# Turning the expert blocks' token rows two blocks ahead, from two buffers

## The chip, the cores and the metric
The kernel runs as one launch on one core of a Trainium2 chip. The metric is device time in microseconds (us) of the whole launch; lower is better. The engines are called by the names of the profile: PE (TensorE), DVE (VectorE), ACT (ScalarE), POOL (GpSimd), SP (the queue that issues most loads).

## The reference
All is float32, 1024 tokens of width 1024, through two transformer blocks. The first has a gated recurrence and attention as its mixer and then mixture 1; the second has a gated linear recurrence and pooling, and then mixture 2. The change touches only the two mixtures of experts:

```python
# mixture 1: 32 experts, 2 per token; mixture 2: 64 experts, 8 per token, and a shared expert
def block(rows, e):                       # rows that were routed to expert e
    return (silu(rows @ w_gate[e]) * (rows @ w_up[e])) @ w_down[e]     # 1024 -> 256 -> 1024
out[token] = sum over its experts of weight * block(row of token, expert)
```

## The kernel before
`dispatch` sorts the (token, expert) pairs by expert and pads each expert's list, so that a block has 128 rows: two lanes of 64 rows with an expert each in mixture 1 (`L` = 2), four lanes of 32 rows in mixture 2 (`L` = 4). `experts` then runs over the blocks; their number is known only on the chip. Three blocks are written out, the others run in a loop of four steps with a test before each. Every engine runs its own `step(i, turn, rounds)` and the engines meet at semaphores.

- SP loads each expert's weights (3 MB) into a ring of 5 (mixture 1) or 4 (mixture 2) places, as places come free.
- POOL (`gather`) copies the block's row numbers to `idx` and issues four indirect DMAs (`gather_quads`), one for each quarter of a row, into one of two buffers `xb`. In mixture 2 each row carries its expert weights too (`width` is larger). POOL also scatters finished rows of mixture 2 into the sums in DRAM, with addition (`scatter`, L1937 to L1942). Its order is gather(i+1), scatter(i-2), gather(i+2), and so on.
- DVE turns the gathered rows (`turn_x`, a transpose of 128 x 1024) into `x_t`, of which there is one: `work[:, 0]` in mixture 1, `more[:, 0]` in mixture 2. It stages the weights of all lanes but the first, from the ring to a place with a fixed address (`stage_gate_up` L2134, `stage_down` L2142), makes `hid` = silu x up, and copies the turned activations `h_ps` to `hid_t`.
- PE multiplies: gate and up (L1998 for lane 0, L2003 for the others, 8 pieces), then the down projection of the block before (`finish`, L2029 and L2034), then two transposes of `hid` (`turn_hidden`, L2014).
- ACT takes the silu (L2088). In mixture 2 it stages lane 1's weights (L2054, L2062) and reads the weight of each row for its lane's expert out of `xb` into `share` (`take_share`, L2071), which scales the copy of `y` (L2080). In mixture 1 it copies `y` unscaled (L2077) and issues its store.

The lane's expert is a number in SBUF. `value_load` reads it into a register of the engine's queue (TENSOR_LOAD in the trace, at L2126 on DVE and L2047, L2070 on ACT), and the address of the weights is worked out from it (FUSED_REGOPS). These run in the queue ahead of the engine, but not ahead of a wait that stands before them.

The order of DVE's work on block i, which the change alters, is in `step` of the vector engine: wait for the gate/up product of block i, turn the rows of i+1, first piece of i+1's staging, `hid`, the other pieces, `hid_t`, down weights of block i. The gather of block b waits until block b-2 is turned, and in mixture 2 until its shares are read.

## Time and profile before

| | us |
|---|---|
| median of 3 runs | 3459.66 |
| profiled execution | 3456.23 |
| span of its trace | 3454.5 |
| PE busy in the span | 3008.7 (87%) |
| DVE busy | 1850.5 (54%) |
| ACT busy | 1175.2 (34%) |
| POOL busy | 844.0 (24%) |

The span goes from the first to the last instruction. The table's busy times are sums over the whole program, which has stages with different limits. Mixture 1 lies between 1404 and 1716 us of the span, mixture 2 between 2417 and 3395. The mean granted TensorE clock of the execution was 0.943 of full.

### The profile page before, as it was taken

The page shows a single profiled execution, that of the slowest core. Times are in us where ns is not written, and L with a number is a line of the kernel's source. Part 1 is how long each engine was busy: PE and PEld are TensorE (multiplying, and loading weights), DVE is VectorE, ACT ScalarE, POOL GpSimd, SP SyncE. Part 2 cuts the span into 40 slices and gives each one's busy share as a digit, 9 for nine tenths or more (in the row PEclk, how much of TensorE's full clock was granted, in tenths as well). Part 3 has the DMA queues.
Part 4 walks back from the last instruction along what each step waited for, and adds up shares of the span by engine and source line. Part 5 has one row for each costly group of instructions (what it writes and reads, how often), then busy time and mean ns, then how long its engine had stood idle before and what let it go on. Part 6 is the DMA issues. An engine that isn't in the chain of part 4 may idle for free. (4 is left out here: it accounts for less than half of the span.)

```text
span 3454.5 us, 53892 instructions
## 1 busy us (share of the span) xinstructions
PE 3008.7 (87%) x17215; PEld 1422.8 (41%) x17216; DVE 1850.5 (54%) x2896; ACT 1175.2 (34%) x1672; POOL 844.0 (24%) x906
## 2 busy tenths in 40 slices
PE   8999989987999996689779998987888888888882
PEld 4444445544665444223257773444222222222220
DVE  3323234445775123445456773344677777777775
ACT  2222223343553001011133330211555555555554
POOL 1100000000000000455320000001566666666662
PEclk9999999997999997899979998999999999999996
DMA  6311021124131024699531002023778998898875
GB/s 231 113 70 42 0 85 49 52 70 95 50 86 62 25 87 166 266 416 417 223 137 37 24 27 100 34 102 119 256 240 292 342 358 281 298 301 277 296 230 175
DMA packets 188176, 564.41 MB, mean 163 GB/s; under 512 B 25341, under 2 KB 103777, under 8 KB 150913
## 3 DMA queue, kind: packets, MB, share of 16 engines
q1 hardware_dynamic: 146576, 425.10, 32.5%
q0 software_dynamic: 36528, 125.21, 13.5%
q10 hardware_dynamic: 4968, 12.74, 0.9%
q8 instruction: 63, 1.03, 0.1%
q14 instruction: 41, 0.33, 0.0%
HBM read 462.12 MB, written 100.86 MB: 163 GB/s over the span
## 5 line engine op out<-in xcount | busy, mean ns | idle before, releaser
L1998 PE MATMUL gu_ps<-w_gu,more 128*32 x1152 | 552.0, 636 | 90.3 <-DVE more L2134 44.7
L2003 PE MATMUL gu_ps<-second,more 128*32 128x512 f32 x1152 | 552.3, 636 | 0.0
L2003 PE MATMUL gu_ps<-h,more 128*32 128x512 f32 x1152 | 552.3, 636 | 0.0
L2003 PE MATMUL gu_ps<-more 128*32 128x512 f32 x1152 | 552.3, 636 | 0.0
L1467 POOL DMA_INDIRECT moe_xb<-token_rows,moe_idx x400 | 439.9, 1100 | 106.8 <-issue 93.2
L1561 POOL COPY moe_idx<-moe_slot_idx 128x4 int32<-128x4 int32 x4 | 0.6, 189 | 1814.8 <-DVE moe_slot_idx L1740 1814.8
L2029 PE MATMUL y_ps<-w_dn,hid_t 128*32 (+1 forms) x768 | 349.9, 599 | 12.2 <-issue 8.9
L2034 PE MATMUL y_ps<-h,hid_t 128*32 128x512 f32 (+1 forms) x768 | 349.9, 599 | 0.0
L362 PE MATMUL front<-second,wcol 128*128 128x512 f32 x768 | 332.1, 595 | 4.8 <-ACTq L68 2.4
L1998 PEld LDWEIGHTS gu_ps<-w_gu,more 128*32 128x32 f32 x1152 | 127.8, 116 | 437.4 <-issue 437.4
L2054 ACT ACTIVATE second<-w_gu 128x2048 f32 x146 | 271.1, 1904 | 101.2 <-issue 65.5
L2134 DVE COPY h<-w_gu 128x1024 f32 (+1 forms) x342 | 263.4, 771 | 61.2 <-SPq L1863 32.2
L2122 DVE STREAM_TRANSPOSE more<-moe_xb 128x1024 f32<-128x1024 f32 x73 | 151.1, 2070 | 218.2 <-PE gu_ps L2003 215.3
L2034 PE MATMUL y_ps<-second,hid_t 128*32 128x512 f32 x1152 | 262.7, 598 | 0.0
L362 PEld LDWEIGHTS front<-second,wcol 128*128 128x128 f32 x768 | 146.4, 191 | 189.7 <-issue 189.7
L2088 ACT ACTIVATE act_g<-gu_ps 128x256 f32<-128x256 f32 x96 | 36.8, 383 | 551.0 <-PE gu_ps L2003 551.0
L1998 PE MATMUL gu_ps<-w_gu,work 128*64 x384 | 174.5, 608 | 41.1 <-DVE work L2122 20.1
L2134 DVE COPY more<-w_gu 128x1024 f32 x292 | 201.7, 691 | 0.0
L2029 PEld LDWEIGHTS y_ps<-w_dn,hid_t 128*32 128x32 f32 (+1 forms) x768 | 90.3, 118 | 238.7 <-issue 238.7
L1942 POOL DMA_INDIRECT token_sums<-h,idx_y x71 | 177.6, 2502 | 11.9 <-issue 10.4
L2003 PE MATMUL gu_ps<-h,work 128*64 128x512 f32 x384 | 174.7, 609 | 0.0
L2062 ACT ACTIVATE second<-w_dn 128x2048 f32 x72 | 137.0, 1903 | 0.0
(487 smaller groups left out, 5740.1 us busy)
## 6 DMA issues: line engine op xcount, KB each, us to landing
w_gu<-in_w_gate_dram SPq DMA_DIRECT2D x96, 1024.0 KB, 11.6
w_gu<-in_w_up_dram SPq DMA_DIRECT2D x96, 1024.0 KB, 13.8
w_dn<-in_w_down_dram SPq DMA_DIRECT2D x96, 1024.0 KB, 11.2
wcol<-in_w_in_dram SPq DMA_DIRECT2D x12, 1024.0 KB, 5.0
qk_by_head<-stage SPq DMA_DIRECT2D x32, 384.0 KB, 3.8
qk<-qk_by_head SPq DMA_DIRECT2D x16, 768.0 KB
expert_rows<-h ACTq DMA_DIRECT2D x24, 512.0 KB, 2.6
w_gu<-in_w_in_dram SPq DMA_DIRECT2D x20, 512.0 KB, 4.4
```

Source lines behind the costliest of these rows:

```text
L362: last = nc.tensor.matmul(ps[:, slot, c, h * BANK:(h + 1) * BANK], wcol[:, k, kc, c * P:(c + 1) * P], G.u[:, kc, h * BANK:(h + 1) * BANK], ...
L1467: g.indirect_dma_start(G.xb[:, slot, a, :], None, pieces, bass.IndirectOffsetOnAxis(ap=G.idx[:, slot, a:a + 1], axis=0)).then_inc(G.xb_in[ ...
L1942: g.indirect_dma_start(out_d, bass.IndirectOffsetOnAxis(ap=idx_y[:, slot:slot + 1], axis=0), y[:, slot, :], None, compute_op=ALU.add).then ...
L1998: nc.tensor.matmul(gu_ps[0:SIZE, slot], x_t[:, c, 0:SIZE], w_gu[:, bass.ds(ws, 1), :, c, :].rearrange("p o g n -> p (o g) n"), start=c == ...
L2003: last = nc.tensor.matmul(gu_ps[at, slot], x_t[:, c, at], st_gu[a][:, :, c, :], start=c == 0, stop=c == C - 1)
L2029: nc.tensor.matmul(y_ps[0:SIZE, cs], hid_t[:, c, 0:SIZE], w_dn[:, bass.ds(ws, 1), c, cs].rearrange("p o n -> p (o n)"), start=c == 0, stop ...
L2034: last = nc.tensor.matmul(y_ps[at, cs], hid_t[:, c, at], st_dn[a][:, c, cs], start=c == 0, stop=c == FC - 1)
L2054: s.activation(st_gu[1][:, :, cs, :], w_gu[:, bass.ds(ws, 1), :, cs, :].rearrange("p o g c n -> p (o g) c n"), ACT.Copy).then_inc(act_g_st ...
L2062: s.activation(st_dn[1].rearrange("p c n -> p (c n)"), w_dn[:, bass.ds(e % W, 1)].rearrange("p o c n -> p (o c n)"), ACT.Copy).then_inc(ac ...
L2088: s.activation(act_g[:], gu_ps[:, slot, 0, :], ACT.Silu).then_inc(silu_done, 1)
L2122: d.transpose(x_t.rearrange("p c (a j) -> p a c j", j=QUARTER), xb[:, slot, :, 0:SUB].rearrange("p a (i c) -> p a c i", c=C)).then_inc(x_r ...
L2134: d.tensor_copy(st_gu[a][:, :, cs, :], w_gu[:, bass.ds(ws, 1), :, cs, :].rearrange("p o g c n -> p (o g) c n")).then_inc(g_staged, 1)
```

## The change
- `x_t` becomes a list of two: in mixture 1 `work` grows from one row buffer to two; in mixture 2 the second is `spent`, the place that held the routing scores and the mask `G.m`, which nobody needs any more by then. PE reads `x_t[slot]`.
- DVE turns the rows of block i+2 at the end of its work on block i, after `stage_down(i)`, where it waits for the gather of block i+2. The rows of blocks 0 and 1 are turned ahead of the loop. The turn of i+1 at the head of the step is gone.
- The copy of `h_ps` to `hid_t` moves from DVE to ACT. It stands behind `stage_gate_up(i + 1)` and ahead of `take_share(i + 1)` and the copy of `y`; ACT waits there for the transposes (`h_turned`).
- `xb` has `lanes // 2` buffers (`XB`): two in mixture 2 as before, one in mixture 1. The gather of block b waits for `x_ready` of `b + 1 - XB`: in mixture 2 that is still block b-2 turned, in mixture 1 it is now block b-1. `dispatch` gathers one block ahead in mixture 1 instead of two.

```diff
 def gather_quads(g, G, rows_d, slot):
-        g.indirect_dma_start(G.xb[:, slot, a, :], None, pieces, bass.IndirectOffsetOnAxis(
+        g.indirect_dma_start(G.xb[:, slot % G.xb.shape[1], a, :], None, pieces, bass.IndirectOffsetOnAxis(
...
-            for b in range(2):
+            for b in range(G.xb.shape[1]):
                 gather_quads(g, G, rows_d, b)
...
-            x_t = work[:, 0].rearrange("p (c n) -> p c n", c=C)
+            x_t = [rows.rearrange("p (c n) -> p c n", c=C) for rows in (work[:, 0], work[:, 1])]
...
-            x_t = more[:, 0].rearrange("p (c n) -> p c n", c=C)
+            x_t = [rows.rearrange("p (c n) -> p c n", c=C) for rows in (more[:, 0], spent)]
...
             def gather(b, slot):
-                pool.wait_ge(x_ready, b - 1)
+                pool.wait_ge(x_ready, b + 1 - XB)
                 if not by_slot:
-                    pool.wait_ge(share_ready, b - 1)
+                    pool.wait_ge(share_ready, b + 1 - XB)
...
-            for i in range(1, 4):
+            for i in range(XB - 1, 4):
                 gather(i + 1, (i + 1) % 2)
...
             # ACT, step
                 if ON_ACT:
                     stage_gate_up(i + 1)
+                a.wait_ge(h_turned, i + 1)
+                s.activation(hid_t[:], h_ps, ACT.Copy).then_inc(h_ready, 1)
                 if not by_slot:
                     take_share(i + 1, (turn + 1) % 4,
...
             # DVE, step
                 v.wait_ge(gu_ready, i + 1)
-                v.wait_ge(x_in[1 - slot], (i + 1) // 2 * 64 + 64 if isinstance(i, int) else rounds * 4 + 128)
-                turn_x(1 - slot)
                 stage_gate_up(i + 1, (0,))
                 v.wait_ge(silu_done, i + 1)
                 d.tensor_tensor(hid[:], act_g[:], gu_ps[:, slot, 1, :], ALU.mult).then_inc(hid_ready, 1)
                 stage_gate_up(i + 1, range(1, PIECES))
-                v.wait_ge(h_turned, i + 1)
-                d.tensor_copy(hid_t[:], h_ps).then_inc(h_ready, 1)
                 stage_down(i)
+                v.wait_ge(x_in[slot], i // 2 * 64 + 128 if isinstance(i, int) else rounds * 4 + (128 + 64 * (1 - slot)))
+                turn_x(slot)
 
             stage_gate_up(0, range(PIECES))
-            v.wait_ge(x_in[0], 64)
-            turn_x(0)
+            for b in range(2):
+                v.wait_ge(x_in[b], 64)
+                turn_x(b)
...
-    G.xb = sb(f"moe_xb{E}", [P, 2, QUADS, width])
+    G.xb = sb(f"moe_xb{E}", [P, lanes // 2, QUADS, width])
...
-            with nc.sbuf_tensor("work_1", [P, 1, D], F32) as work:
+            with nc.sbuf_tensor("work_1", [P, 2, D], F32) as work:
...
-            scores = moe.enter_context(nc.sbuf_tensor("logits_2", [P, T, E2], F32))
+            spent = moe.enter_context(nc.sbuf_tensor("scores_mask", [P, 2, T * E2], F32))
+            scores, G.m = [spent[:, i].rearrange("p (t e) -> p t e", e=E2) for i in range(2)]
```

## Rows read from the trace of the kernel before
**Rows 1.** Busy time by stretch: mixture 1 (from its first turn) and mixture 2.
```profile
core 0: us, PE busy (x) PEld busy (x) DVE busy (x) ACT busy (x) POOL busy (x), PEclk, DMA share, GB/s
1404.00:1716.00 312.00, 271.23 (x1200) 92.20 (x1200) 151.53 (x146) 33.78 (x48) 156.24 (x144) 0.97 0.87 352
2417.00:3395.00 978.00, 834.62 (x7032) 254.54 (x7028) 720.43 (x936) 553.55 (x647) 616.96 (x643) 0.95 0.85 282
```
**Rows 2.** The same view, start of one gate/up product in mixture 2.
```profile
2829.60:2833.00 3.40, 3.37 (x16) 0.80 (x20) 3.40 (x6) 2.31 (x2) 2.35 (x3) 0.51 1.03 414
```
**Rows 3.** Timeline of one block of mixture 2: start, duration, engine, line, operation.
```profile
2798.02 2.06 DVE L2122 STREAM_TRANSPOSE more<-moe_xb 128x1024 f32<-128x1024 f32 x1 [2.07 <-PE gu_ps L2003]
...
2800.00 0.70 DVE L2134 COPY h<-w_gu 128x1024 f32 x1
...
2801.22 0.41 DVE L2152 TENSOR_TENSOR hid<-act_g,gu_ps 128x256 f32<-128x256 f32 x1
...
2801.69 0.50 PE L2014 MATMUL h_ps<-ident,hid 128*128 128x128 f32 x2 [0.30 <-DVE hid L2152]
...
2803.13 0.61 PE L1998 MATMUL gu_ps<-w_gu,more 128*32 x1 [0.94 <-ACT second L2054]
...
2803.47 1.12 ACT L2080 ACTIVATE h<-y_ps,share 128x1024 f32<-128x1024 f32 x1
...
2804.77 0.24 POOL L1937 COPY idx_y<-moe_slot_row 128x1 int32 x1 [3.25 <-ACT h L2080]
...
2809.17 1.02 POOL L1467 DMA_INDIRECT moe_xb<-token_rows,moe_idx  x1
...
2810.39 2.07 DVE L2122 STREAM_TRANSPOSE more<-moe_xb 128x1024 f32<-128x1024 f32 x1 [2.22 <-PE gu_ps L2003]
```
**Rows 4.** DVE's register reads (min/median/max ns), then timeline and chain of another block.
```profile
L2126 DVEq TENSOR_LOAD <-moe_blk_e x339: 297/306/1650, 1400.5 to 3383.6; - x170
...
2822.95 1.01 POOL L1467 DMA_INDIRECT moe_xb<-token_rows,moe_idx  x1
...
2825.99 0.69 DVE L2134 COPY h<-w_gu 128x1024 f32 x1 [1.01 <-issue]
...
2829.63 1.05 PE gu_ps L1998
```
**Rows 5.** Waits of mixture 2 by engine and releaser: total us, times, longest.
```profile
DVE h L2134 <- issue: 27.2, 54, 1.1
...
DVE more L2122 <- DMA moe_xb<-token_rows,moe_idx: 2.9, 1, 2.9
```
**Rows 6.** Chain through the block of rows 3: two of ACT's reads for the shares.
```profile
2799.86 0.27 ACTq L2070
...
2800.57 0.28 ACTq L2070
```
**Rows 7.** Timeline of mixture 1: POOL and DVE, at its head, at 1543 and at 1580 us.
```profile
1410.48 0.95 POOL L1467 DMA_INDIRECT moe_xb<-token_rows,moe_idx  x1 [0.30 <-issue]
...
1543.44 1.23 DVE L2134 COPY h<-w_gu 128x2048 f32 x1 [3.55 <-SPq L1863]
...
1579.62 2.03 DVE L2122 STREAM_TRANSPOSE work<-moe_xb 128x1024 f32<-128x1024 f32 x1 [5.87 <-PE gu_ps L2003]
...
1583.22 2.76 POOL L1467 DMA_INDIRECT moe_xb<-token_rows,moe_idx  x1
...
1584.63 1.23 DVE L2142 COPY h<-w_dn 128x2048 f32 x1
...
1588.79 0.95 POOL L1467 DMA_INDIRECT moe_xb<-token_rows,moe_idx  x1 [0.30 <-issue]
...
1591.61 2.03 DVE L2122 STREAM_TRANSPOSE work<-moe_xb 128x1024 f32<-128x1024 f32 x1 [5.75 <-PE gu_ps L2003]
```
**Rows 8.** Gather issues to landing, 1443 to 1675 and from 1675; DMA, 1440 to 1680 us.
```profile
DMA to landing us min/median/max: 6.2/6.8/8.9
...
DMA to landing us min/median/max: 2.8/2.8/6.4
...
DMA packets 17472, 99.83 MB, mean 416 GB/s; under 512 B 2798, under 2 KB 2798, under 8 KB 7780
```

More of the change, by code:

```diff
@@ L1795, in expert_state, with experts @@
     G.wd_v = wd_d.rearrange("l e (p c) n -> (l e) p (c n)", c=FC)
-def experts(nc, G, E, NB, W, rows_d, out_d, loaded, stage, work, by_slot=False, more=None, then=()):
+def experts(nc, G, E, NB, W, rows_d, out_d, loaded, stage, work, by_slot=False, more=None, spent=None, then=()):
     ph = phase(nc)
@@ L1812, in experts @@
         xb, idx, mark = G.xb, G.idx, G.mark
+        XB = xb.shape[1]
         act_g = ph.sb("act_g", [P, F_EXP])
@@ L1920, in gather @@
             def gather(b, slot):
-                pool.wait_ge(x_ready, b - 1)
+                pool.wait_ge(x_ready, b + 1 - XB)
                 if not by_slot:
-                    pool.wait_ge(share_ready, b - 1)
+                    pool.wait_ge(share_ready, b + 1 - XB)
                 g.tensor_copy(idx[:, slot, :], G.slot_idx[:, bass.ds(b, 1), :].rearrange("p o a -> p (o a)")).then_inc(
                     idx_ready, 1)
-                pool.wait_ge(idx_ready, 2 * b - 3)
+                pool.wait_ge(idx_ready, 2 * b + (1 - 2 * XB))
                 g.tensor_tensor(mark[:, slot:slot + 1], G.tok[:, 0:1], G.tok[:, 0:1], ALU.add).then_inc(idx_ready, 1)
@@ L1976, in _ @@
             if not by_slot:
-                pool.wait_ge(x_ready, n + 1)
+                pool.wait_ge(x_ready, n + 2)
                 pool.wait_ge(share_ready, n + 1)
@@ L1997, in step @@
                         pe.wait_ge(act_g_staged, 2 * i + (c * 2 // C + 1))
-                    nc.tensor.matmul(gu_ps[0:SIZE, slot], x_t[:, c, 0:SIZE],
+                    nc.tensor.matmul(gu_ps[0:SIZE, slot], x_t[slot][:, c, 0:SIZE],
                                      w_gu[:, bass.ds(ws, 1), :, c, :].rearrange("p o g n -> p (o g) n"),
@@ L2002, in step @@
                         at = slice(a * SIZE, (a + 1) * SIZE)
-                        last = nc.tensor.matmul(gu_ps[at, slot], x_t[:, c, at], st_gu[a][:, :, c, :],
+                        last = nc.tensor.matmul(gu_ps[at, slot], x_t[slot][:, c, at], st_gu[a][:, :, c, :],
                                                 start=c == 0, stop=c == C - 1)
@@ L2070, in take_share @@
                     e = a.value_load(G.blk_e[0:1, k, bass.ds(b, 1)], min_val=0, max_val=E - 1)
-                    last = s.activation(share[at, turn:turn + 1], xb[at, turn % 2, k, bass.ds(e + SUB, 1)], ACT.Copy)
+                    last = s.activation(share[at, turn:turn + 1], xb[at, turn % XB, k, bass.ds(e + SUB, 1)], ACT.Copy)
                 last.then_inc(share_ready, 1)
@@ L2121, in turn_x @@
             def turn_x(slot):
-                d.transpose(x_t.rearrange("p c (a j) -> p a c j", j=QUARTER),
-                            xb[:, slot, :, 0:SUB].rearrange("p a (i c) -> p a c i", c=C)).then_inc(x_ready, 1)
+                d.transpose(x_t[slot].rearrange("p c (a j) -> p a c j", j=QUARTER),
+                            xb[:, slot % XB, :, 0:SUB].rearrange("p a (i c) -> p a c i", c=C)).then_inc(x_ready, 1)
             def stage_gate_up(b, pieces):
@@ L2170, in moe_state @@
     G.w = w[:].rearrange("p (t k) -> p t k", k=K)
-    G.m = sb(f"moe_m{E}", [P, T, E])[:]
+    if lanes == 2:
+        G.m = sb(f"moe_m{E}", [P, T, E])[:]
     G.slot_idx = sb(f"moe_slot_idx{E}", [P, NB + 5, QUADS], I32)[:]
@@ L2980, in program @@
             with nc.sbuf_tensor("more_2", [P, 5, D], F32) as more:
-                experts(nc, G, E2, NB2, W2, rows2_d, sum_d, W_EARLY, first[:], second[:], more=more[:], then=[
+                experts(nc, G, E2, NB2, W2, rows2_d, sum_d, W_EARLY, first[:], second[:], more=more[:],
+                        spent=spent[:].rearrange("p i n -> p (i n)"), then=[
                         (ln[:, 0], A["ln2_g_2"]), (ln[:, 1], A["ln2_b_2"])])
```

## The prediction
> **What bounds the kernel now.** I read the busy times of the two mixtures of experts first, then one block of each as a timeline, and last the chain of waits and what each wait sums to. Mixture 1 lasts 312 us (24 block steps, near 12.1 us each in its even middle), mixture 2 978 us (71 steps from the end of one gate/up product to the next, 13.6 us each on average) [rows 1]. Nothing outside these 1290 us of a 3454.5 us span is touched by what matters here. The reader is to see in [rows 1] that TensorE is busy 87% and 85% of the two stages, that DVE has half of mixture 1 free and a quarter of mixture 2, and that the granted clock in mixture 2 is 0.95 on average: a mean between its two levels, 2.4 and 1.2 GHz. [Rows 2] is the start of one product right after a gap, at 0.51: the lower level. So about a tenth of mixture 2 runs at half clock.
>
> One block of mixture 2 is in [rows 3], with 2798.02 (the end of a gate/up product) as zero. DVE turns the next block's rows: 2.06 us. Its first staging copy starts at 1.98, the second at 2.61, `hid` at 3.20; TensorE, done with the down projection by 3.4, starts to turn `hid` at 3.67, and its next gate/up product starts at 5.11. The next turn comes at 12.37, so the step is about 12.3 us. So the path from one product to the next is turn, two copies, `hid`, transposes, and some 0.9 us of TensorE's own register work. The diff takes the first link out. The question is what stood beside it.
>
> **Part 1: the turn leaves the head of DVE's block.** Before a copy can be issued DVE's queue must read two expert numbers and do arithmetic on them, and it does that while the transpose runs. In [rows 4] such a read takes 0.306 us (median) and up to 1.65 us. In the fast block the first copy starts at 1.98 us, 0.08 before the transpose is over, so reads and arithmetic are done by then too: I take 1.95 us for them, against 2.06 for the transpose. Both begin when the gate/up product ends, before and after the change, because the wait for the product stands ahead of the reads in the queue. The first staging copy therefore moves by 0.0 to 0.2 us. That the reads, not the transpose, often end last is in [rows 4] too: the first copy at 2825.99 comes 1.01 us after the transpose ended, for "issue", and TensorE's next product starts at 2829.63, 6.7 us after the last one ended at 2822.95 or so (the gather's first issue stands at the same moment), against 5.1 in the fast block. In the waits, DVE's copies stood idle for "issue" 27.2 us over 54 times [rows 5]. My value is 0.05 us a step, 71 steps: **-4 us** (bounds 0 and 71 x 0.2 = -14 us).
>
> The turn goes behind the down-projection copies. DVE was idle 2.22 us there in this fast block [rows 3] and the 2.07 us transpose takes its place; the `hid_t` copy (0.4 us, like `hid`'s) leaves DVE, which gives room. If the room is too small, the turn runs past the end of the product by a few tenths, still under the 1.95 us of reads. The cover is gone only when the rows land after the product ended, the same point as now. That gather wait happened once, 2.9 us [rows 5]. The staging copies of the next block, and through them TensorE, are what is queued behind it.
>
> **Part 2: ACT copies `hid_t`.** The copy itself I put at 0.4 us, as DVE's operation of the same shape on `hid` takes 0.41 [rows 3], and nobody needs it before the next down projection, 8 us later. What costs is the new wait for the transposes. Behind it in ACT's queue are the four share reads, the copy of `y`, and the staging of the down weights. Now the expert numbers for the shares are read ahead, while two staging copies run: [rows 6] shows reads at 2799.86 and 2800.57, 0.71 us apart, long before the `y` copy at 2803.47. After the change they start only when the transposes are done (4.2 us), take four times 0.7 = 2.8 us, and `y` starts at about 7.5 us instead of 5.45 [rows 3]. ACT still ends near 10.5 of 12.3 us, so TensorE does not wait for it. But GpSimd does: it waited 3.25 us for `y` [rows 3], then issues the scatter of sums and the next gather. Both move by 2 us, less what the end of DVE's copies gives back; the gather that started at 11.15 will start at 12.3 to 13.2, around the start of the following block. Rows then land about 1 to 2 us later. Most blocks have more than that in hand; for a handful in the busy middle (the one wait of now among them) I put 1 us each, **+6 us** (0 to +25).
>
> **Part 3: one gather buffer in mixture 1.** This is the term that decides. With one buffer the gather of block b cannot start before the turn of block b-1 is issued and over, and the turn of block b cannot start before that gather has landed. So turn and gather form a loop with one block in it, and the step can't be shorter than it. From [rows 7]: turn at 1579.62, first gather issue at 1583.22, fourth at 1588.79, 9.17 us from the start. The first issue takes 2.76 us there and ends at 1585.98, as DVE's last copy ends at 1585.86; at the head of the stage, which [rows 1] cuts at the first turn's start (1404.00), DVE is idle and the fourth issue stands at 1410.48, 6.48 us after. From issue to landing it takes 6.8 us while weights stream (76 issues), 2.8 us behind the last weights [rows 8]. The loop is thus
> - 9.17 + 6.8 = 16.0 us, copies in the way and weights streaming (as now);
> - 6.48 + 6.8 = 13.3 us, weights only;
> - 9.17 + 2.8 = 12.0 us, copies only; 6.48 + 2.8 = 9.3 us, neither.
>
> The present step is 12.0 to 12.1 us (1579.62 to 1591.61, [rows 7]). Today each gather has two steps for it, and a landing 13.9 us after its buffer came free (16.0 less the turn) costs nothing. DMA carries 416 GB/s without a gap through most of the stage [rows 8], so the loop begins at 13.3 to 16. It then eases: a step longer than 12 us leaves DMA air, as the bytes per block are the same, and at 14 us the load falls to 12/14, so that some landings come near 2.8. Against that, a turn that starts late sits right before DVE's copies, and the first issue is blocked each time. I take 14.0 us, nearest to the mean of 16.0, 13.3 and 12.0, for the blocks between the first two and the end of the weights, 21 blocks: 21 x 1.9 = **+40 us** (21 x 0 to 21 x 3.9 = 0 to +82). TensorE's extra idle time will lower its clock in some blocks, which is beside the loop and not added. One stall for weights, 3.55 us [rows 7], goes, as the weights get ahead: **-5 us** with what hung on it. The head of the stage costs nothing: the second block's fourth issue would be at 1410.48 as the third's is now, with 2.8 us to landing, and its turn would end at 1415.3, about when the first product does.
>
> The Trainium skill (Trainium Kernel Development and Optimization, section Best Practices) says to double-buffer so that DMA overlaps with compute; that speaks against this part, and by that rule alone the whole loop is exposed, at most the +82 above. The skill's page "SBUF — State Buffer" (section SBUF: two separate sides) says that a gather issued by GpSimd stalls while DVE makes a copy in its two-port mode. The trace agrees: 2.76 us against 0.95 us for the same issue [rows 7]. It is the reason why a turn late in the step is worse than one early in it.
>
> In mixture 1 ACT's `y` copy moves by 1 us for the new wait and nothing waits for it. Moved memory (`spent`, `G.m`) costs nothing: no instruction is added. Mixture 2's two turns ahead of the loop add 2.07 us to DVE while TensorE does its first block.
>
> **The sum.** -4 + 6 + 40 - 5 = +37 us. The profiled execution took 3456.2 us, 1.7 above its span and 3.4 below the median of the runs, 3459.7; on the median this gives **3497 us**, +1.1%. About 2% is what a measurement of this kernel can tell from no change.
>
> **The rivals.**
> *The register reads come free, and mixture 2 drops to its fast step.* The block in [rows 3] takes 12.3 us; long reads make the gap 1.6 us longer, 13.9, and half clock in the 3.4 us of [rows 2] costs 1.7 more, 15.6. The long reads of [rows 4] begin with the gather's first issue at 2822.95, just behind the scatter; that they wait for one of the two is my reading. Part 2 moves both by 1 to 2 us. If that is enough to put them behind the reads, every step is 12.3: 71 x (13.6 - 12.3) = -92 us, and with mixture 1 at +35 the time is 3403. For it: the order in queue. Against it: my estimate puts the gather 0.1 to 0.9 us after the product's end, still on the second read.
> *The loop in mixture 1 fits.* If gathers of a longer step land in 2.8 us, the loop is 12.0 us and nothing is lost: 3459.7 - 4 + 6 - 5 = 3457. Against it: DMA at 416 GB/s at the start.
> *The loop stays as long as today's row (slower by more than 2%).* Place: DVE's wait for `x_in` at the end of a block of mixture 1, price 16.0 - 12.1 = 3.9 us a block, +82 us: 3539. It decides from the point at which the turn starts after the product's end, because then copies and weights are both in the way again, and the step can't get back. For it: each single term is a row of now. The same sign comes from mixture 2 if the shifted scatter meets the reads in every block: 14.3 us, an estimate a third of the way from the mean of 13.6 to 15.6, +50.
> *The edit does nothing for the path it is aimed at.* This is inside my forecast: the reads hide the turn.
>
> **How the numbers follow.** Forecast (mixture 1 at +20 to +60, mixture 2 within 20 of now) 0.42; mixture 2 fast 0.14; loop fits 0.18; loop at full length or reads met every block 0.26. Faster than 3390 needs the fast mixture 2 and the fitting loop together: 0.07. Slower than 3529 takes the last case: 0.25. Between: 0.68. The range runs from 3400, the fast mixture 2 with the loop paid, to 3550, the full loop and a little more.
>
> **What would show it.** Mixture 1: DVE's transpose waits for the DMA of `moe_xb` at nearly every block, 1 to 4 us, and the stage lasts 330 to 370 us instead of 312. Mixture 2: first copy still 2.0 us after the product in fast blocks and 3 in slow ones; share activations 0.7 us apart; GpSimd's scatter starting 2 us later. I am wrong if mixture 1 keeps its 312 us, or if mixture 2 changes by more than 20 us; then the reads' lengths are to be looked at first, and the granted clock beside them.

## The result and the profile after

The changed kernel takes 3513.2 us (median of 4 runs, 3505.9 to 3517.7) against 3459.7 for the kernel before (median of 3; a fourth run of it took 7999.7 us and is left out of the comparison): ratio 1.0151, 95% interval 1.0126 to 1.0176. It is slower by 1.5%. Its profiled execution took 3516.4 us, span 3514.6, clock 0.940.

Where the 60 us between the two spans (3514.6 - 3454.5) lie is read from ACT's silu, one per block, at the end of its gate/up product. The groups of that operation in each mixture, the kernel before first (count, min/median/max in ns, first and last start in us), then the same two rows of the changed kernel:

```profile
L2088 ACT ACTIVATE act_g<-gu_ps x24: 383/383/384, 1415.1 to 1701.5; 128x256 f32<-128x256 f32 x24
L2088 ACT ACTIVATE act_g<-gu_ps x72: 383/383/385, 2425.5 to 3379.8; 128x256 f32<-128x256 f32 x72
```
```profile
L2089 ACT ACTIVATE act_g<-gu_ps x24: 383/383/384, 1411.2 to 1747.7; 128x256 f32<-128x256 f32 x24
L2089 ACT ACTIVATE act_g<-gu_ps x72: 383/383/384, 2470.4 to 3441.8; 128x256 f32<-128x256 f32 x72
```

Mixture 1 went from 286.4 to 336.5 us (23 steps, 12.45 to 14.63 each), **+50.1**. Mixture 2 went from 954.3 to 971.4 us (71 steps, 13.44 to 13.68), **+17.1**. The first silu is 3.9 us earlier, and the rest (between the mixtures 724.0 to 722.7, the tail 74.6 to 72.8) gives 3 us back. Below, the end of a gate/up product is always the start of this silu.

These are single executions. Two of the kernels below (m1_old, m1_two) run mixture 2 exactly as the changed kernel does, and there it took 974.8 and 965.4 us. So the +17.1 stands for something between +11 and +20, and a difference in mixture 2 of less than some 10 us is not shown by one execution. The four kernels with the changed kernel's mixture 1 (it, no_scatter, plain_scatter and swap_only) took 336.5 to 339.9 us there; the +50 is far outside of that.

*Mixture 1* answers to [rows 7]. DVE and POOL, two timelines of one turn-gather-turn round (start, duration, engine, line, operation, idle before and what ended it):

```profile
1453.23 2.01 DVE L2125 STREAM_TRANSPOSE work<-moe_xb 128x1024 f32<-128x1024 f32 x1 [11.72 <-DMA moe_xb<-token_rows,moe_idx]
1455.17 1.18 DVE L2137 COPY h<-w_gu 128x2048 f32 x1
...
1469.00 2.03 DVE L2125 STREAM_TRANSPOSE work<-moe_xb 128x1024 f32<-128x1024 f32 x1 [10.05 <-DMA moe_xb<-token_rows,moe_idx]
```
```profile
1455.44 0.96 POOL L1926 COPY moe_idx<-moe_slot_idx 128x4 int32 x1 [10.05 <-DVE work L2125]
...
1456.81 2.27 POOL L1467 DMA_INDIRECT moe_xb<-token_rows,moe_idx  x1
...
1461.88 0.95 POOL L1467 DMA_INDIRECT moe_xb<-token_rows,moe_idx  x1 [0.30 <-issue]
```

The loop is whole here: the turn at 1453.23 frees the one buffer, POOL's first issue follows 3.58 us later and its fourth 8.65, and the next turn starts when the rows have landed, 15.77 us after the last. The first issue takes 2.27 us beside DVE's copies, the others 0.95. And the turn stands ahead of the next block's copies (1455.17), so the whole block is late with it. Summed over the mixture:

```profile
DVE work L2125 <- DMA moe_xb<-token_rows,moe_idx: 206.0, 24, 12.4
```

The 24 turns of this stretch all waited for the rows, 206 us in total, 8.6 on average (the prediction had put 1 to 4 us); most of that is time in which DVE had nothing else to do, so this is no price. The price is the step.

*Mixture 2* answers to [rows 3, 4]. The chain of waits at the start of the product that began after a slow gap, the ACT, DVE and POOL timelines of the same block:

```profile
2820.71 0.91 DVEq L2129
2822.02 0.72 DVEq L2129
2826.46 0.63 DVE h L2137
2827.16 1.06 PE gu_ps L1999
```
```profile
2820.06 2.06 DVE L2125 STREAM_TRANSPOSE scores_mask<-moe_xb 128x1024 f32<-128x1024 f32 x1 [1.98 <-DMA moe_xb<-token_rows,moe_idx]
2823.38 0.76 DVE L2137 COPY h<-w_gu 128x1024 f32 x1 [1.26 <-issue]
```
```profile
2818.54 1.65 POOL L1943 DMA_INDIRECT token_sums<-h,idx_y  x1
...
2820.82 1.01 POOL L1467 DMA_INDIRECT moe_xb<-token_rows,moe_idx  x1
```
```profile
2826.51 0.20 ACT L2072 ACTIVATE share<-moe_xb 32x1 f32 x1 [0.33 <-issue]
2827.16 0.20 ACT L2072 ACTIVATE share<-moe_xb 32x1 f32 x1 [0.44 <-issue]
...
2828.89 1.11 ACT L2081 ACTIVATE h<-y_ps,share 128x1024 f32<-128x1024 f32 x1
```

The product ended at 2820.59. DVE's two reads of expert numbers take 0.91 and 0.72 us instead of 0.31 each, so the first copy starts 2.79 us after the product (1.80 in a quick block, one that nothing disturbs), and TensorE's product 6.57 after. TensorE's first piece, 1.06 us long, is at the lower clock (granted clock 0.50 from 2827.2 to 2830.0); at full clock the first piece takes 0.61, as in [rows 3]. ACT's share activations come one by one behind `hid_t`, and `y` starts 8.3 us after the product, 7.15 in a quick block, where [rows 3] had 5.45. Over the mixture, DVE's reads longer than 0.5 us went from 45 to 94, and blocks whose first copy starts more than 2.4 us after the product from 27 to 54 of 71. The reads of L2129 in the changed kernel (count, min/median/max in ns):

```profile
L2129 DVEq TENSOR_LOAD <-moe_blk_e x284: 297/311/1633, 2470.4 to 3428.9; - x142
```

The gap between products grew from 5.70 to 6.08 us on average (+27 us). The products themselves were shorter in this execution, 7.67 to 7.53 (-10): 18 instead of 26 of them lasted over 8 us, partly at the lower clock. That second number is not firm: m1_old and m1_two, with the same mixture 2, had 28 and 15 such products.

### The profile page after: what moved, and what is told of

Its sections match the earlier page's. It is cut to its first block and busy times, and to the rows that moved or that the text cites. A ratio compares the mean times of both kernels' runs of the same rounds, so it can differ in the third digit from the quotient of the medians.

```text
span 3514.6 us, 53911 instructions
## 1 busy us (share of the span) xinstructions
PE 3017.9 (86%) x17215; PEld 1423.1 (40%) x17216; DVE 1823.9 (52%) x2802; ACT 1212.8 (35%) x1768; POOL 761.8 (22%) x908
## 3 DMA queue, kind: packets, MB, share of 16 engines
q0 software_dynamic: 36528, 125.21, 13.6%
q8 instruction: 63, 1.03, 0.1%
## 5 line engine op out<-in xcount | busy, mean ns | idle before, releaser
L1999 PE MATMUL gu_ps<-w_gu,scores_mask 128*32 x576 | 278.8, 641 | 41.9 <-DVE more L2137 26.6
L1999 PE MATMUL gu_ps<-w_gu,more 128*32 x576 | 263.0, 611 | 48.7 <-DVE more L2125 16.3
L2004 PE MATMUL gu_ps<-second,scores_mask 128*32 128x512 f32 x576 | 278.9, 641 | 0.0
L2004 PE MATMUL gu_ps<-h,scores_mask 128*32 128x512 f32 x576 | 278.9, 641 | 0.0
L2004 PE MATMUL gu_ps<-more,scores_mask 128*32 128x512 f32 x576 | 278.8, 641 | 0.0
L2004 PE MATMUL gu_ps<-second,more 128*32 128x512 f32 x576 | 263.1, 611 | 0.0
L2004 PE MATMUL gu_ps<-h,more 128*32 128x512 f32 x576 | 263.1, 611 | 0.0
L2004 PE MATMUL gu_ps<-more 128*32 128x512 f32 x576 | 263.1, 611 | 0.0
L1999 PE MATMUL gu_ps<-w_gu,work 128*64 x384 | 195.3, 668 | 32.4 <-DVE h L2137 16.2
L2004 PE MATMUL gu_ps<-h,work 128*64 128x512 f32 x384 | 195.4, 668 | 0.0
```

What stands on the lines that cost most here:

```text
L1999: nc.tensor.matmul(gu_ps[0:SIZE, slot], x_t[slot][:, c, 0:SIZE], w_gu[:, bass.ds(ws, 1), :, c, :].rearrange("p o g n -> p (o g) n"), start ...
L2004: last = nc.tensor.matmul(gu_ps[at, slot], x_t[slot][:, c, at], st_gu[a][:, :, c, :], start=c == 0, stop=c == C - 1)
```

## The experiments

All are edits of the changed kernel except one. "M1" and "M2" are the times from the first to the last silu of each mixture in the profiled execution; long reads are DVE's register reads over 0.5 us between 2430 us and the end of M2. Each ratio is to runs of the kernel before that were made beside the kernel in question; their medians lay between 3459.4 and 3466.4 us, so that medians of two kernels compare to within some 7 us only.

| kernel | median us | ratio to before (95%) | M1 | M2 | long reads |
|---|---|---|---|---|---|
| before | 3459.4 to 3466.4 | 1 | 286.4 | 954.3 | 45 |
| changed | 3513.2 | 1.0151 (1.0126 to 1.0176) | 336.5 | 971.4 | 94 |
| m1_old | 3473.9 | 1.0039 (1.0026 to 1.0051) | 286.9 | 974.8 | 88 |
| m1_two | 3466.9 | 1.0017 (1.0005 to 1.0028) | 286.8 | 965.4 | 97 |
| reads_ahead | 3448.0 | 0.9969 (0.9958 to 0.9980) | 333.3 | 907.9 | 48 |
| act_late | 3506.9 | 1.0141 (1.0123 to 1.0159) | 332.7 | 964.9 | 32 |
| dve_h | 3500.2 | 1.0114 (1.0089 to 1.0139) | 331.0 | 959.1 | 52 |
| no_scatter | 3421.0 (1 run) | | 339.9 | 871.6 | 0 |
| plain_scatter | 3454.2 (1 run) | | 338.5 | 907.5 | 53 |
| before_reads | 3407.9 | 0.9841 (0.9816 to 0.9865) | 288.8 | 901.3 | 46 |
| swap_only | 3416.9 | 0.9852 (0.9829 to 0.9875) | 339.6 | 871.5 | 2 |
| best | 3382.9 | 0.9779 (0.9755 to 0.9803) | 283.3 | 880.4 | 61 |
| best_g | 3305.5 | 0.9547 (0.9524 to 0.9570) | 283.9 | 811.7 | 5 |
| best_gpe | 3302.2 | 0.9531 (0.9511 to 0.9550) | 283.5 | 804.8 | 13 |

**m1_old: mixture 1 as before, but for ACT's copy.**

```diff
-    G.xb = sb(f"moe_xb{E}", [P, lanes // 2, QUADS, width])
+    G.xb = sb(f"moe_xb{E}", [P, 2, QUADS, width])
...
                 v.wait_ge(gu_ready, i + 1)
+                if by_slot:
+                    v.wait_ge(x_in[1 - slot], ...)
+                    turn_x(1 - slot)
                 stage_gate_up(i + 1, (0,))
...                                      # in mixture 1 no turn at the end of the step
```


> Mixture 1 alone goes back to two gather buffers, one set of turned rows and the turn at the head of DVE's block; ACT still copies hid_t in both mixtures and mixture 2 is as in the changed kernel. From the first to the last silu mixture 1 took 286.4 us before and 336.5 after, +50.1 of the +56 us between the medians. Theory (the turn and the gather form a loop through the one buffer): these 50 us go, minus about 1 us because the third gather comes back into the head of the stage; 3513 - 50 + 3 = 3463 to 3467 us, DVE's transpose of mixture 1 waits for no DMA. Rival (ACT's new wait in mixture 1 makes the down weights late): mixture 1 stays near 336 us and the time near 3513.

M1 is 286.9 us, 0.5 from before, with ACT's wait still in it. So the loop through the one buffer (with the turn's new place) is all of the +50, and ACT's wait costs mixture 1 nothing. The median is 7 us above the top of my interval. M2 took 3.4 us more than in the changed kernel's profiled run, with the same code; the rest I can't place.

**m1_two: turn two ahead in mixture 1, with two gather buffers.**

```diff
+    G.xb = sb(f"moe_xb{E}", [P, 2, QUADS, width])
...
-            x_t = [... for rows in (work[:, 0], work[:, 1])]
+            x_t = [... for rows in (work[:, 0], stage[:, 7])]      # y has one buffer, stage[:, 6]
```


> Mixture 1 keeps the turn two blocks ahead at the end of DVE's block but has two gather buffers again (the room comes from a single buffer for y there, whose next copy waits for the store before). Theory (loop through the one buffer): the waits of 1 to 6 us for the rows go. What the turn costs at the head of the block would then be seen too: steps of the changed kernel's mixture 1 in which no wait stood took 10.9 to 11.7 us against 12.0 to 12.1 before, so 23 steps of 11.2 give 258 us, 78 less: 3435; if the weights' DMA becomes the bound, which was at 416 GB/s without a gap, 12.0 us a step stay: 276 us, 60 less: 3453. Rival (the turn two blocks ahead costs by its place, as it stands before the next block's copies, not by the buffer): some waits of 1 us stay, 3480 to 3513.

This separates the buffer from the turn's place: no turn waits for rows any more. What then happens is the most instructive thing in mixture 1. Quick steps are 11.2 us against 12.1 before, and the total is 286.8, the same as before. The windows (length, busy us and count of PE, PEld, DVE, ACT, POOL, granted clock, DMA share, GB/s) and the wait that ended the longest stall:

```profile
1426.00:1506.00 80.00, 76.99 (x354) 26.57 (x352) 41.08 (x35) 11.78 (x21) 29.74 (x42) 1.00 1.00 403
1506.00:1526.00 20.00, 12.48 (x50) 3.95 (x48) 5.77 (x5) 1.68 (x3) 5.14 (x8) 0.83 1.01 417
1591.00:1670.00 79.00, 76.28 (x350) 26.33 (x348) 40.99 (x35) 11.77 (x21) 27.75 (x41) 1.00 1.02 414
```
```profile
1515.06 1.23 DVE L2142 COPY h<-w_gu 128x2048 f32 x1 [12.98 <-SPq L1864]
```

The DMA share is 1.00 to 1.02 in quick stretch and stall alike. Seven steps at 10.9 to 12.1 us use up the weights that were ahead, then DVE stands until an expert's weights land; four such steps (20.3, 16.2, 15.0, 18.5 us) pay back all that the quick ones gained. The kernel before had the same share, 1.01, from 1440 to 1680 us. So mixture 1 is bound by its weights at about 12.45 us a step, and the turn at the head cost nothing there. (The kernels at the end of this section, with quick steps of 10.9 us, come to 283.3 to 283.9 us, 3 less.) My 3453, the DMA case, was nearer than 3435, but 14 us too low, as I had taken 12.0 for 12.45.

**reads_ahead: DVE reads the next expert numbers ahead of the wait.**

```diff
+                es = numbers(i + 1)          # the value_loads of stage_gate_up
                 v.wait_ge(gu_ready, i + 1)
-                stage_gate_up(i + 1, (0,))
+                stage_gate_up(i + 1, (0,), es)
```


> The changed kernel with one move: DVE reads the next block's two expert numbers before it waits for the gate/up product, not after it. Theory (the reads now set when the first staging copy starts: 1.8 us after the product's end in quick blocks, 2.81 on average): the first copy starts 0.3 to 0.8 us after it, hid is done before TensorE's down projection ends (3.4 us), and the gap between products, 6.08 us on average, goes to down projection, transposes and TensorE's own reads: 3.4 + 1.45 = 4.85. That is 1.2 x 71 = 87 us less in mixture 2, and little in mixture 1, whose loop stays: about 3426 (3400 to 3450). Rival (the gather's landing or the turn takes the reads' place at once): a gain under 20 us, 3495 to 3513, with DVE's transpose waiting for the DMA in most blocks of mixture 2.

-65 us, 63.5 of them in M2. In an undisturbed block the first copy starts 0.33 us after the product, `hid` is done before the down projection, and the step is 10.87 us, below anything in either kernel. So the reads set the head of the block once the turn had left it. But the average step is 12.79, not lower, for the next thing stands right behind:

```profile
DVE more L2125 <- DMA moe_xb<-token_rows,moe_idx: 63.4, 27, 5.3
DVE scores_mask L2125 <- DMA moe_xb<-token_rows,moe_idx: 51.9, 25, 4.7
```

In the window from 2470 to 3360 us, 52 turns wait for their rows. In 45 blocks the turn ends behind the product's end, in 29 of them by more than 1.8 us; in the changed kernel it is 19 and 2. My rival's mechanism, the landing of the rows, is what took part of the 87 us that I expected; 65 came.

**act_late: `hid_t` on ACT, behind the shares. dve_h: `hid_t` back on DVE,** behind the gate/up staging copies, as before. The first of the two:

```diff
-                a.wait_ge(h_turned, i + 1)
-                s.activation(hid_t[:], h_ps, ACT.Copy).then_inc(h_ready, 1)
                 if not by_slot:
                     take_share(i + 1, ...)
+                a.wait_ge(h_turned, i + 1)
+                s.activation(hid_t[:], h_ps, ACT.Copy).then_inc(h_ready, 1)
```


> The changed kernel with one move: ACT makes its copy of hid_t behind the activations that take in the shares, so that its reads run ahead of the wait again. Theory (the later scatter and gather meet DVE's two reads in more blocks: first copy more than 2.4 us after the product in 54 of 71 steps against 27 before): y starts near 5.9 us instead of 7.2 to 8.6, scatter and gather follow 1.5 us earlier, first copies come back to a mean of 2.3 to 2.5 us, mixture 2 is 15 to 30 us shorter: 3483 to 3498. Rival (ACT's place does nothing, the two traces differ in mixture 2 by clock and chance): 3505 to 3518.

> The changed kernel with part 2 undone: DVE copies hid_t again, behind its second staging copy, and ACT has no wait for the transposes. Theory (the copy on ACT starts y 2 us later and with it scatter and gather, which is what mixture 2 lost): y starts near 5.4 us after the product, the first copy comes back to 2.3 us on average, mixture 2 is 10 to 25 us shorter: 3488 to 3503. The kernel with the copy later on ACT had the first copy at 2.32 us and still gained only 6.5 us in mixture 2, as more products began at half clock (34 against 18). Rival (that again: the reads' gain is given back by the clock): 3503 to 3513. Third (DVE is late with the turn for want of the 0.4 us): slower than 3513, with DVE's transpose behind the product's end in more blocks.

With either, long reads fall from 94 to 32 and 52, `y` starts at 6.3 and 5.7 us on average instead of 8.2, and the first copy at 2.32 and 2.40 us instead of 2.81: the later scatter was what put more reads beside it. The three executions of the changed mixture 2 (94, 88 and 97 long reads, first copy at 2.81, 2.66 and 2.78 us) leave no doubt of that. Of the 0.4 to 0.5 us a step, some 30 us, only 6.5 and 12.3 us reach M2's length, as products longer than 8 us are 34 and 30 here, against 18 in the changed kernel's execution and 28 and 15 in the two others with its mixture 2. Which products start at the lower clock stays open.

In time, act_late shows no gain: 1.0141 and 1.0151 are well within each other's intervals, and 964.9 is the M2 of m1_two. dve_h is 13 us faster by the ratios, with an uncertainty of 12, and its M2 is 12.3 us shorter. So part 2 accounts for about 12 of mixture 2's 17 us, and the 12 is barely resolved. What is left, part 1 alone, is +5 and not resolved at all.

**no_scatter and plain_scatter: which of two neighbours holds the reads.** [Rows 4] left open whether the long reads wait for the scatter or for the gather.

```diff
-                g.indirect_dma_start(out_d, ..., y[:, slot, :], None, compute_op=ALU.add).then_inc(y_out[slot], 16)
+                pool.wait_ge(idx_y_ready, 2 * b + 2)                                   # no_scatter
+                pool.sem_inc(y_out[slot], 16)                                          # no_scatter
+                g.indirect_dma_start(out_d, ..., y[:, slot, :], None).then_inc(y_out[slot], 16)   # plain_scatter
```


> The changed kernel, with the addition of each block's rows to the sums in DRAM left out in mixture 2 (all but the last block), so the output lacks them; GpSimd keeps its waits and its index work, only the one DMA per block is missing. Theory (the scatter's data, which land while DVE reads the expert numbers, make the reads long): hardly any read of DVE in mixture 2 lasts over 0.5 us, the first copy starts 1.8 us after the product in nearly every block instead of 2.81 on average, and the gather starts 1.65 us earlier as well. Mixture 2 then takes about 12.2 us a step, 100 us less: 3410. Rival (the gather's issues make them long): reads of 0.6 to 1.6 us stay, now at the end of the block before or at its start, wherever the gather's first issue stands; mixture 2 changes by less than 40 us: 3475 to 3513.

> The changed kernel with the scatter of mixture 2 as plain writes: the rows replace those in DRAM and are not added to them, so the sums are incomplete. The same instruction, packets and bytes without the addition. Theory (scatter data as such): nothing changes, 3505 to 3518, reads over 0.5 us about as many. Rival (the addition, whose 4096-byte packets took 0.45 to 0.78 us beside the reads and 0.33 elsewhere): reads fall to 0.3 us and mixture 2 loses 50 to 100 us: 3413 to 3463.

DVE's reads in mixture 2, counted with min/median/max in ns, without the scatter and with a plain one:

```profile
L2129 DVEq TENSOR_LOAD <-moe_blk_e x288: 298/304/321, 2474.4 to 3348.7; - x144
```
```profile
L2129 DVEq TENSOR_LOAD <-moe_blk_e x276: 297/305/1322, 2470.2 to 3341.6; - x138
```

Without the scatter no read of DVE or ACT is longer than 0.33 us, and M2 is 99.8 us shorter: without the scatter the gather's issues hold up no read. The addition matters too: as plain writes there are still 53 long reads, but what they have above 0.31 us sums to 17 us, not 69. Neither of my two answers for plain_scatter was whole: 64 us of the 100 hang on the addition, the rest on the data. Both kernels leave out part of the output and ran once. (The packet times in the last answer come from single stretches; over the whole mixture the median 4096-byte packet beside a long read takes 0.33 us, as elsewhere.)

The trace of the changed kernel says the same more sharply. Of DVE's 434 reads in mixture 2, 97 begin 2.05 to 3.75 us after a scatter's issue starts, and 92 of them are long; of the other 337, two are.

**before_reads: the kernel before, with the reads ahead.** Same edit as above, ahead of the two waits; the turn stays at the head.

> The kernel before with one move: DVE reads the next block's two expert numbers before it waits for the gate/up product; the turn stays at the head of its block, and nothing else of the change is in. In the changed kernel the same move gave 65 us. Theory (turn and reads stand side by side at the head, so each alone hides the other): the turn's 2.06 us stay ahead of the first copy, only the long reads' excess goes: first copy at 2.05 us in nearly every block instead of 2.46 on average, 0.4 x 71 = 29 us and some clock: 3425 to 3440 against 3461. Rival (the reads alone are the bound, the turn never was): as much as in the changed kernel, 65 us: 3396. Rival (the long reads just move to another place in the block and hit the same): 3455 to 3465.

-54 us, far more than the 20 to 36 expected. Its quick step is 12.2 us (12.3 before): the turn is still there. But only 3 blocks start late and 8 products run long at the lower clock (27 and 26 before). I had priced the excess of the reads at 29 us, and "some clock" at nothing to speak of: the gaps gave 71 x (5.70 - 5.37) = 23 us, the products 71 x (7.67 - 7.26) = 29 us. So 54 us could be had in the kernel before by the place of two reads alone, without the change. And with the reads ahead, the change as it is gives mixture 2 nothing more: 907.9 us in reads_ahead, whose quick step is 1.3 us shorter, against 901.3 here. What the quick step gains there is lost to rows that come late.

**swap_only: the gather ahead of the scatter.** One place in POOL's order, in mixture 2, and one gather more ahead of the loop.

```diff
-                    gather(i + 1, 1 - u % 2)
+                    gather(i + 1 + early, (u + 1 + early) % 2)        # early = 1 in mixture 2
                     if not by_slot:
                         scatter(i - 2, u % 2, ...)
```


> The changed kernel with one edit: in mixture 2 GpSimd issues each gather ahead of the scatter that stood before it. DVE's reads, ACT's copy of hid_t and mixture 1 stay as in the changed kernel. Theory (the scatter's additions land while DVE reads the expert numbers, which is what makes the reads long; with the gather first the scatter is issued 4 to 7 us after the product): reads over 0.5 us fall from 94 to under 15 as in the kernel that also reads ahead, the first copy starts 1.8 us after the product, mixture 2 goes to the 12.3 us a step of the kernel without scatter, 100 us less: 3413 (3400 to 3430). Rival (reading ahead is what gets the reads away from the scatter, the order of the gather only brings the rows earlier, which are in time here anyway): 3490 to 3513.

3416.9, -96 us from one edit (-103 by the ratios), and M2 to within 0.1 us of the kernel without a scatter; the theory held. Some 72 us of it are shorter gaps (6.08 to 5.07 us), 28 shorter products. POOL's and DVE's timelines around a product's end at 2701.81, and DVE's reads over the mixture:

```profile
2700.32 0.96 POOL L1467 DMA_INDIRECT moe_xb<-token_rows,moe_idx  x1 [0.30 <-issue]
2701.58 0.95 POOL L1467 DMA_INDIRECT moe_xb<-token_rows,moe_idx  x1 [0.30 <-issue]
2702.83 0.95 POOL L1467 DMA_INDIRECT moe_xb<-token_rows,moe_idx  x1 [0.30 <-issue]
...
2706.26 2.05 POOL L1943 DMA_INDIRECT token_sums<-h,idx_y  x1 [1.31 <-issue]
```
```profile
2699.04 2.06 DVE L2128 STREAM_TRANSPOSE more<-moe_xb 128x1024 f32<-128x1024 f32 x1
2703.61 0.69 DVE L2140 COPY h<-w_gu 128x1024 f32 x1 [2.51 <-issue]
```
```profile
L2132 DVEq TENSOR_LOAD <-moe_blk_e x288: 297/305/344, 2470.3 to 3344.4; - x144
```

Three gather issues stand around the product's end, right beside the reads, and the copy starts 1.80 us after it. From 2470 us on no read of this line takes over 0.344: the gather does not disturb them. The scatter is 4.4 us behind the product, out of the way. And the turn at 2699.04 is over 0.7 us before the product ends, with rows that came in time.

**best, best_g, best_gpe: put together.** best is m1_two, reads_ahead and act_late; best_g adds swap_only; best_gpe also moves TensorE's transposes of `hid` behind its read of the expert number.

> Three edits together on the changed kernel: two gather buffers again in mixture 1 (gave 46 us), DVE's reads ahead of the wait for the product (gave 65 us), ACT's copy of hid_t behind the shares (gave 6 us). Theory (mixture 1 and mixture 2 are separate, and the last two edits meet in the landing of the rows, which the reads-ahead kernel waited for, 115 us in all in the two rows of DVE's transpose): gains add, and with the gather 1.5 us earlier some of those waits go: 3513 - 46 - 65 - 6 = 3396, less 0 to 40: 3356 to 3396. Rival (with scatter and reads both moved they meet again at the end of DVE's block, and the turn is late): 3396 to 3420, no better than the kernel before with its reads ahead (3408).

> The same three edits, and in mixture 2 GpSimd issues each gather one place earlier in its order, ahead of a scatter which waits for y (one more gather in front, rows of one more unused block gathered at the end). Theory (the turn two blocks ahead needs its rows a block earlier, and the scatter, which stands before the gather in GpSimd's queue, holds that gather until 12.5 us after the product though buffer and shares are free at 7): the gather starts near 7.5 us instead of 12 to 13, rows land before DVE is done with its copies, the steps of mixture 2 are the undisturbed 10.9 to 11.4 us wherever weights are there: 71 x 11.6 = 824 us against 971 in the changed kernel, with mixture 1 back at 287: 3513 - 147 - 46 = 3320 (3290 to 3360). Rival (DMA: mixture 2 already has a DMA share of 0.89 at 12.8 us a step, so weights stall it at 11.4 and more on uneven blocks): 3350 to 3390.

> The fastest kernel so far (3305) with TensorE's transposes of hid moved behind its own read of the next block's expert number. Theory (TensorE reads its number between the transposes and the next product, and that read lies on the path): in its undisturbed steps of 10.87 us the transposes start at 3.30 and the product at 3.73; at most the 0.1 to 0.3 us between go, 71 x 0.2 = 14 us: 3291. Rival (TensorE's queue runs ahead and the read is already hidden): 3298 to 3310, the steps stay at 10.87.

3382.9, 3305.5 and 3302.2: best and best_g as in their theories, best_gpe as in its rival. The second and third are 4.5% and 4.7% under the kernel before; between them no difference is shown, as their intervals overlap. best still had late blocks (22 of 71 with the first copy over 2.4 us behind the product), and its mixture 2 is no shorter than that of swap_only with its one edit; best_g has 1 late block. What is left is seen in the window of mixture 2 of best_gpe:

```profile
2410.00:3225.00 815.00, 783.61 (x7014) 242.61 (x7010) 703.99 (x857) 575.18 (x711) 602.01 (x637) 1.00 0.96 337
```

TensorE is busy 96% of the time at full clock and the DMA share is 0.96: the gather again waits in places (27 and 25 turns, 2.3 us at most), and the quick step stays at 10.87.

## Why the prediction was right, and where it was not

The forecast was 3497 in 3400 to 3550, slower with the loop in mixture 1 as the deciding term. The measured 3513.2 is in the range and on that side. The range is wide: the kernel before and the prices of all three rivals (3403, 3457, 3539) lie in it too, so the total alone says little for the mechanism. What bears it out is mixture 1, measured apart. Term by term:

- **Part 3, the loop (+40, 0 to +82): right, 10 too small.** The loop stands in the trace as put together from [rows 7, 8]: 15.77 us in the round shown, against 16.0 for the loaded case. The average step was 14.63, I took 14.0; and the step to compare with was 12.45, not 12.1. m1_old shows that this is all of mixture 1's loss. The Trainium skill (Trainium Kernel Development and Optimization, section Best Practices) has the rule to double-buffer so that DMA runs beside compute. The runs agree: giving up the second buffer cost 50 us.
- **The stall for weights (-5): wrong.** I took [rows 7]'s 3.55 us as something that a slower loop frees. It was the mark of the real bound: mixture 1 waits for its weights in sum, at about 12.45 us a step, as m1_two shows. The consequence was missed as well: no edit to the head of a block could have gained more than some 3 us in mixture 1.
- **Part 1, the turn leaves the head (-4, 0 to -14): mechanism right, size not shown.** The first copy comes 1.80 us after the product in quick blocks (1.95 forecast), and the quick step went from 12.3 to 12.05. The reads had been beside the turn and hid what it gave; with the reads ahead as well it is 10.87. But the -4 itself can't be seen: dve_h, which has part 1 without part 2, took 4.8 us more in mixture 2 than the kernel before, and that is within what executions differ by.
- **Part 2, ACT's copy (+6, 0 to +25): size within bounds, mechanism wrong.** `y` at 7.5 us and the gather 0.1 to 0.9 us behind the product's end were right (7.15 to 8.6; mostly 0.2 to 0.4). But I priced late landings, and the trace has 19 turns that end behind the product's end, of which only two (3.1 and 3.4 us behind) outlast the 1.8 us of the reads by much. The cost came from the scatter meeting DVE's reads in 54 blocks instead of 27. I had this mechanism as the second half of the last rival, at +50 and in every block. Moved back (dve_h) it returns about 12 us. So the number in the sum came near for another reason than the one given: that is luck.
- **The first rival, mixture 2 at its quick step, 3403:** its price was nearly right and its trigger wrong. 71 steps at 12.27 us are what swap_only and no_scatter measure, 83 us under the kernel before; I had 92, as I took the mean step for 13.6 where silu to silu it is 13.44. The 2 us by which part 2 moved the scatter put it onto the reads, not behind them; moving it by half a block put it clear. What the prediction called "my reading" (that reads wait for scatter or gather) left open the one thing that decides this, and no row of before was looked up that tells the two apart.
- **Clock:** put at 1.7 us for a late block and left out of the sum. The shorter products give back 10 us in the profiled execution of the changed kernel, but m1_old, with the same mixture 2, has them 5 us longer than before in sum, so the sign is not shown. They are 29 of before_reads' 53 us in M2.

The sum was +37; mixtures 1 and 2 gave +50.1 and +17.1, and 7 us came back at the head, between the mixtures and in the tail, none of which I had counted.

## What to carry to other kernels

Two things that run side by side ahead of the same operation hide each other: in an undisturbed block, moving only one gives almost nothing (0.25 us of 12.3 for the turn, 0.1 for the reads), moving both gave 1.4 us. Such a gain is only as good as what stands behind it: here the rows came late, and the whole of mixture 2 got it only when the gathers were issued earlier as well (11.4 us a step in best_g, 12.8 in reads_ahead). And a thing that is hidden in the quick block can still decide the slow ones: moving the reads alone gave 54 us. Before a buffer is taken away to pay for another, add up the loop that goes through it (free, issue, landing, use) and compare it with the step; here 16 us against 12. And look at the order in a queue before its timing: the gather stood behind a scatter that it does not depend on, and exchanging the two was worth more (96 us) than every edit to the engines that waited.

## What was not expected of the hardware

- A register read from SBUF that takes 0.31 us takes up to 1.65 us while an indirect DMA writes rows to DRAM with addition: 94 of 434 such reads on DVE from 2430 us on in the changed kernel, 0 of 434 without the scatter. Gather issues beside the reads leave them at 0.30 to 0.34. As plain writes the scatter still lengthens 53 reads, to 1.32 us at most. ACT's reads are hit in the same way (43 in the changed kernel, none without the scatter).
- A scatter under way is not enough for it. In the changed kernel 50 of ACT's reads begin 2.05 to 3.75 us after a scatter's issue starts, and 42 are long; in swap_only it is 134, and 17 are long. Two things differ there: no gather issue follows the scatter, and the scatter's packets come later and spread out (median start 7.1 us after its issue, against 4.3). Which of the two spares the reads was not tried apart, nor why a read is held up at all.
- The first gather issue beside DVE's copies took 2.27 us (0.95 for the others), as in [rows 7]. The Trainium skill, page "SBUF — State Buffer", section SBUF: two separate sides, has the rule that such an issue stalls while DVE copies in its two-port mode; the trace agrees. In mixture 2, where DVE's copies are 0.7 us long instead of 1.2, the changed kernel's third and fourth issues, where they fell beside a copy, took 1.03 and 1.29 us in the median, 1.42 at most.
- The number of products that run long at the lower clock varies between executions of the same mixture 2: 18, 28 and 15 over 8 us, with the first copy at 2.81, 2.66 and 2.78 us on average. With it at 2.32 (act_late) there were 34, more than in any of the three; one execution each does not settle whether the shorter wait had a part in that.
